# One gelu for two expert slots on ScalarE, in a two-layer trunk with expert retrieval

## The chip, the cores and the metric

The kernel runs on one core of a Trainium2 chip, as one program. The metric is the time of one execution on the device, in microseconds; the figure given is the median of three runs.

## The reference

Two layers over 512 tokens of width 1024. Each layer has a token mixer (eight heads of forgetting attention, a gated spatial mixer, a short gated convolution, one input and one output projection) and then an expert retrieval. For each token, eight heads choose 16 experts each out of 16384, so 128 experts per token:

```python
def chunk(args):
    xc, ec, gc = args
    a = jnp.einsum('chkd,cd->chk', expert_u[ec], xc)
    w = jax.nn.gelu(a) * gc
    return jnp.einsum('chk,chkd->cd', w, expert_v[ec])
```

The row of `expert_u` is multiplied with the token and summed, the gelu of that sum times the gate is the expert's weight, and the weighted rows of `expert_v` are summed into the token. `gc` is a softmax over each head's 16 scores. The result is added to the residual; a final RMSNorm ends the trunk.

## The kernel before

**Slots.** The tokens lie in four tiles of 128 on the partitions. A slot is one expert for each of the 128 tokens of a tile: 128 rows of `uv` (a row of `expert_u` and one of `expert_v`, 8 KB together) gathered by one indirect DMA, 1 MB. A tile has 128 slots in a layer, so 2 x 4 x 128 = 1024 slots in all, numbered n. They pass through a ring (`arena`) of NBUF = 9 places. For slot n:

- POOL waits until the sum of slot n - 9 is done and issues the gather (L842 to L849).
- DVE waits for the landing and makes the dot of the first half with the tile's `h` into `dots` (L1555 to L1559).
- ScalarE waits for the dot, makes its gelu (L1089), times the gate (`wts`, L1093), and the diagonal matrix `diag` with that weight (L1101), after the sum of slot n - 9 has let go of that place.
- TensorE waits for the diagonal and adds diagonal times second half into the PSUM tiles `acc`, four matmuls (L1895), eight records in the profile. For 26 slots of the first tile (`on_vector`, L346: n = 11, 15, ... 111) DVE makes the sum instead, two dots later (L1523), and no diagonal is made.

`dots`, `gelu` and `wts` are small rings of BODY = 9 columns.

**Dense work beside the slots.** The mixer and the query products of later tiles run between the slots. They are written as generators, one for each engine, that yield step by step. Before slot n, TensorE has gone through `due(n)` steps, ScalarE through `due(n - 3)` (ACT_LAG), DVE through `due(n - 3)` and POOL through `due(n - 8)`; `due` comes from weights of the steps and the slots that each pass may use (`pace`, `steps_done`). A pass is one to three tiles of a layer: the first tile alone (before any slot), the second tile, then two tiles, then pairs of tiles for the second layer. So each engine's order is fixed when the program is written, and an engine that waits in a dense step holds its later slots.

**Switches of table.** In attention ScalarE makes an exp of a head's logits (L981) and copies the transposed probabilities (L872). Exp and gelu lie in different tables, and a load (ACT_TABLE_LOAD) stands before the first instruction that needs the other one. The exps of the gates (`gate_exp`, L885) do the same.

**Ends of tiles.** After the dot of the second slot of the next tile DVE waits for all sums of the tile and adds `acc` to `x` (`add_experts`, L1504 to L1515); TensorE starts the next tile's sums after that. The slots' routing (top-k, expert numbers, gates) runs on DVE in pieces between the dots.

In the loop of ScalarE (L1074 to L1102) GROUP is 1: gelu, weight and diagonal are made slot by slot.

Of the kernel before, what the change touches and what calls it, by code (L numbers as in the profile page):

```python
# [8 lines left out]
ACT = mybir.ActivationFunctionType  # L9
# [13 lines left out]
NBUF = 9  # L23
UNITBUF = 3
RING = 4
SIDE = 2
GROUP = 1
WARM_START, WARM_NORM = 12, 3
BODY = 9
ACT_LAG, DVE_LAG, POOL_LAG = 3, 3, 8  # L30
ADD_AT = 1
VEC_LAG = 2
NORM_STEPS = 12
GAP = 10
GATE_STEPS = 6
# [4 lines left out]
P_STEP, PV_STEP, OUT_STEP, AT_STEP, ATT_TAIL = 2, 4, 5, 6, 7  # L40


def trunk_kernel(nc, x_d, norm1_g, w_in, b_forget, sgu_g, w_spatial, b_spatial, conv_w, mix_g, w_out,
# [5 lines left out]
    H = b_forget.shape[1]  # L49
# [14 lines left out]
    SLOTS = PH * K  # L64
    HC = 2
    CHUNKS = PH // HC
# [9 lines left out]
    passes = [(l, tiles) for l in range(L) for tiles in runs[min(l, 1)]]  # L76
    NP = len(passes)
# [12 lines left out]
    inputs = [list(tiles) for _, tiles in passes]  # L90
# [18 lines left out]
    def input_follows(p):  # L109
# [3 lines left out]
    IN = (("G", 0), ("G", 1), ("CC", 0), ("CI", 0), ("CB", 0), ("V", 0), ("V", 1),  # L113
          ("Q", 0), ("Q", 1), ("K", 0), ("K", 1))
# [120 lines left out]
    place, at = {}, 0  # L235
# [11 lines left out]
    def unit_steps(nt):  # L247
        return 2 * nt + 1
# [52 lines left out]
    def pass_steps(p):  # L301
        return len(weights_of[p])
# [6 lines left out]
    def first_slot(p):  # L309
        return first_seq[p] * SLOTS  # L310

    NSLOTS = first_slot(NP)
# [6 lines left out]
    def steps_ahead():  # L319

        return pass_steps(0) - (NQ - 4) * unit_steps(len(passes[0][1])) - tail_steps(0) + TAKE_AT + 2
# [20 lines left out]
    def due(n):  # L342
        return steps_done(n) if n >= 0 else steps_ahead()


    def on_vector(n):  # L346

        return n % 4 == 3 and 8 <= n < SLOTS - 16

    def sums_by_tensor(n):  # L350

# [19 lines left out]
    def routes(n):  # L371

        return [r for r in range(NSLOTS // CS) if 0 <= n - route_at(r)[0] < -(-route_parts(r) // route_at(r)[1])]

    def exp_slot(r):

        a, n = route_at(r)
        return a + (15 if r else 8) // n + 1

    def gates_no(r):  # L380

        return r + 1
# [5 lines left out]
    with ctx:  # L388
# [12 lines left out]
        diag = sb("diag", [P, NBUF, HALF])  # L401
# [18 lines left out]
        identc = sb("identc", [P, HALF])  # L420
# [14 lines left out]
        gate = sb("gate", [P, 2, SLOTS])  # L435
        eidx = sb("eidx", [P, 2, SLOTS], U32)
        dots = sb("dots", [P, BODY])
        gelu = sb("gelu", [P, BODY])
        wts = sb("wts", [P, BODY])
        stat = sb("stat", [P, 112])  # L440
# [20 lines left out]
        for p in range(NP):  # L461
            n, nt, at = len(inputs[p]), len(passes[p][1]), 0
# [29 lines left out]
        for p in range(NP):  # L492
            width = T if p else P * (1 + max(passes[p][1]))
            at = 0 if p else CC * (3 * P * len(inputs[p]) + 2) + (GW + 2 * P) * len(inputs[p])
# [16 lines left out]
        at = 0  # L511
        vals, at = cut(sflat, at, [2 * HC, K])
        kidx, at = cut(sflat, at, [2 * HC, K])
        top, at = cut(sflat, at, [HC, K])
        tidx, at = cut(sflat, at, [HC, K])
        tsel, at = cut(sflat, at, [CS])
        tself, at = cut(sflat, at, [CS])
        epart, at = cut(sflat, at, [2, CS])
# [6 lines left out]
        ss2, r2 = stat[:, 4:6], stat[:, 96:96 + L * TILES]  # L525
# [26 lines left out]
        s_rms = sem("inverse_rms_ready")  # L552
# [19 lines left out]
        s_dot = sem("dot_ready")  # L572
        s_ge = sem("expert_gelu_ready")
        s_wt = sem("expert_weight_ready")
        s_dg = sem("diag_ready")
# [28 lines left out]
        def wait_summed(eng, n):  # L604

            if on_vector(n):
                eng.wait_ge(s_vsum, sums_by_vector(n + 1))
            else:
                eng.wait_ge(s_used, sums_by_tensor(n + 1))
# [38 lines left out]
        roots_before = [3 * p + sum(len(tiles) > 0 for tiles in inputs[:p]) for p in range(NP + 1)]  # L648
# [14 lines left out]
        def advance(work, n, count):  # L663
            for _ in range(n):
                if next(work, None) is None:
                    return
                count[0] += 1
# [187 lines left out]
        def _(act):  # L855
# [26 lines left out]
            def gate_exp(nth, seq, lo, hi):  # L882
                act.wait_ge(s_rms, roots_before[pass_of[seq] + 1])
                act.wait_ge(s_gexp, nth + 1)
                nc.scalar.activation(top[:, lo:hi, :], top[:, lo:hi, :], ACT.Exp, scale=r2[:, seq:seq + 1]).then_inc(s_sc, 1)  # L885
# [185 lines left out]
            nc.scalar.activation(junk16[:, 0:2], ones[:], ACT.Square)  # L1071
            work, count = all_steps(dense, last_norms), [0]
            advance(work, steps_ahead(), count)
            for n in range(0, NSLOTS, GROUP):  # L1074
                seq, j, b = n // SLOTS, n % SLOTS, n % BODY
                for g in range(GROUP):
                    advance(work, due(n + g - ACT_LAG) - count[0], count)
                    for r in routes(n + g):
                        if exp_slot(r) == n + g:
                            gate_exp(gates_no(r), r // CHUNKS, 0 if r else 1, HC)  # L1080
                if n == 0:
                    act.wait_ge(s_gates, 1)
                elif n == K:
                    act.wait_ge(s_gates, gates_no(0) + 1)
                elif j % CS == 0:
                    act.wait_ge(s_gates, gates_no(chunk_no(seq, j // CS)) + 1)
                group = slice(b, b + GROUP)
                act.wait_ge(s_dot, n + GROUP)
                nc.scalar.activation(gelu[:, group], dots[:, group], ACT.Gelu_apprx_tanh,  # L1089
                                     scale=r2[:, seq:seq + 1]).then_inc(s_ge, GROUP)  # L1090
                act.wait_ge(s_ge, n + GROUP)
                for g in range(GROUP):
                    nc.scalar.activation(wts[:, b + g:b + g + 1], gelu[:, b + g:b + g + 1], ACT.Copy,  # L1093
                                         scale=gate[:, seq % 2, j + g:j + g + 1]).then_inc(s_wt, 1)
                if on_vector(n):
                    continue
                act.wait_ge(s_wt, n + GROUP)
                if n >= NBUF:
                    wait_summed(act, n - NBUF)
                for g in range(GROUP):  # L1100
                    nc.scalar.activation(diag[:, (n + g) % NBUF, :], identc[:], ACT.Copy,  # L1101
                                         scale=wts[:, b + g:b + g + 1]).then_inc(s_dg, 1)  # L1102
            advance(work, 10 ** 6, count)
            for t in passes[NP - 1][1]:
                advance(final(t), 10 ** 6, count)
# [2 lines left out]
        def _(dve):  # L1108
# [408 lines left out]
            def add_weighted(n):  # L1517
# [3 lines left out]
                if sums_by_vector(n):  # L1521
                    dve.wait_ge(s_vsum, sums_by_vector(n))
                V.scalar_tensor_tensor(out=x[:, t, :], in0=arena[:, n % NBUF, D:2 * D], scalar=wts[:, n % BODY:n % BODY + 1],  # L1523
                                       in1=x[:, t, :], op0=ALU.mult, op1=ALU.add).then_inc(s_vsum, 1)
# [22 lines left out]
            for n in range(NSLOTS):  # L1547
                seq, j = n // SLOTS, n % SLOTS
                for r in routes(n):
                    if n == route_at(r)[0]:  # L1550
                        plan[r] = routing(passes[0][0] + r // CHUNKS // TILES, r // CHUNKS, r % CHUNKS)
                    for _ in range(route_at(r)[1]):
# [5 lines left out]
                                       op0=ALU.mult, op1=ALU.add,  # L1558
                                       accum_out=dots[:, n % BODY:n % BODY + 1]).then_inc(s_dot, 1)  # L1559
                if n >= VEC_LAG and on_vector(n - VEC_LAG):  # L1560
# [382 lines left out]
```

## Time and profile before

| | |
|---|---|
| median of three runs | 2940.64 us (2939.2 to 2941.06) |
| profiled execution, its own time | 2941.19 us |
| its span | 2939.3 us |
| TensorE matmul busy | 2340.3 us (80%) |
| VectorE (DVE) busy | 2017.8 us (69%) |
| ScalarE (ACT) busy | 1347.4 us (46%) |
| GpSimd (POOL) busy | 1279.9 us (44%) |
| data moved by DMA | 1192.23 MB, of it 1073.81 MB by the gathers' queue |
| granted TensorE clock, mean | 0.821 |

All times of the profile are from one execution. Busy times are those of instructions; register, semaphore and DMA-issuing work is not in them. Matmuls are pipelined and their ends are modelled, so a busy TensorE is not one at its peak. The DMA share is the mean busy share of the sixteen DMA engines; it can be a little over 1, as packets overlap. The flight of a gather is the time from its issue to its landing. A time in a row of the timeline is counted from the start of the span.

### The profile page before, as it was taken

What the parts mean: (1) busy time and instruction counts of PE and PEld (TensorE: products, weight loads), DVE (VectorE), ACT (ScalarE), POOL (GpSimd) and SP (SyncE); (2) the same over time, 40 slices, a digit from 0 to 9 for tenths busy, and PEclk for the clock granted to TensorE, in tenths of its full rate; (3) what the DMA queues carried; (4) which work ended last, traced back from release to release, by engine and by line L of the source; (5) the groups of instructions that cost most, each with busy time, mean ns of one, the idle gap of its engine ahead of it and who ended that gap; (6) DMA issues with size and microseconds to landing.
All of it is one profiled execution on the core that took longest, in us unless ns stands there. A gap on an engine that the chain in (4) does not pass through costs nothing.

```text
span 2939.3 us, 37627 instructions
## 1 busy us (share of the span) xinstructions
PE 2340.3 (80%) x12341; PEld 926.0 (32%) x12350; DVE 2017.8 (69%) x4786; ACT 1347.4 (46%) x3713; POOL 1279.9 (44%) x1063
## 2 busy tenths in 40 slices
PE   9899877898967987787976897888896677666765
PEld 7634344343612342232421343233441111111110
DVE  2778667886378657886458766787547777777544
ACT  2333634954344338634334435853444444444433
POOL 0333344444344434434334433454534555555653
PEclk9999888898968997898977999888897665666566
DMA  9799999999999999999999999999999999999996
GB/s 361 299 352 401 379 410 418 419 420 419 412 419 417 411 417 413 406 417 420 416 416 410 414 414 421 404 398 419 420 420 421 415 421 421 421 411 421 421 421 288
DMA packets 202347, 1192.23 MB, mean 406 GB/s; under 512 B 25384, under 2 KB 38184, under 8 KB 68520
## 3 DMA queue, kind: packets, MB, share of 16 engines
q0 software_dynamic: 147456, 1073.81, 88.6%
q1 hardware_dynamic: 54696, 116.03, 10.5%
q8 instruction: 97, 1.59, 0.2%
q14 instruction: 98, 0.80, 0.1%
HBM read 1187.67 MB, written 2.10 MB: 405 GB/s over the span
## 4 chain that ended last, share of the span: by engine, by line
DMA 46%; PE 29%; DVE 9%; ACT 8%; issue 6%; POOL 2%; SPq 0%; POOLq 0%; DVEq 0%; ACTq 0%
DMA arena<-in_uv,eidx 42%; PE acc L1895 11%; PE bank L1573 7%; DVE arena L1557 5%; PE bank L1821 4%; PE bank L1655 3%; DMA unit<-in_w_in 2%; POOL arena L847 2%; ACT L1089 2%; ACT wts L1093 1%; ACT L981 1%; DMA unit<-in_w_query 1%; ACT gelu L1089 1%; PE bank L1782 1%; ACT diag L1101 1%
## 5 line engine op out<-in xcount | busy, mean ns | idle before, releaser
L847 POOL DMA_INDIRECT arena<-in_uv,eidx x1024 | 1244.9, 1216 | 1467.4 <-PE acc L1895 1187.1
L1895 PE MATMUL acc<-arena,diag 64*64 64x512 f32 x7984 | 1392.8, 785 | 534.6 <-ACT diag L1101 505.4
L1557 DVE CUSTOM_DVE_ANT_0 arena<-arena,h 128x1024 f32<-128x1024 f32 x1024 | 1253.9, 1225 | 732.2 <-DMA arena<-in_uv,eidx 725.2
L1089 ACT ACTIVATE gelu<-dots,stat 128x1 f32<-128x1 f32 x1024 | 299.7, 293 | 1290.0 <-DVE dots L1557 1287.3
L1895 PEld LDWEIGHTS acc<-arena,diag 64*64 64x64 f32 x7984 | 252.8, 157 | 1352.5 <-ACT diag L1101 1174.1
L1101 ACT ACTIVATE diag<-identc,wts 128x64 f32<-128x64 f32 x998 | 347.1, 348 | 32.6
L1093 ACT ACTIVATE wts<-gelu,gate 128x1 f32<-128x1 f32 x1024 | 301.5, 294 | 33.4
L1821 PE MATMUL bank<-h,unit 128*128 128x256 f32 (+1 forms) x1024 | 232.5, 374 | 8.5 <-DMA unit<-in_w_query 8.5
L1821 PEld LDWEIGHTS bank<-h,unit 128*128 128x128 f32 x1024 | 173.0, 198 | 116.7 <-issue 91.0
L1573 PE MATMUL bank<-unit,h 128*128 128x512 f32 (+1 forms) x336 | 138.2, 541 | 0.0
L1655 PE MATMUL bank<-h,unit 128*128 128x256 f32 (+2 forms) x480 | 122.2, 398 | 0.0
L1089 ACT ACT_TABLE_LOAD x89 | 114.2, 1283 | 5.7 <-DVE dots L1557 4.2
L776 POOL TENSOR_TENSOR stat<-stat,neghalf 128x1 f32<-128x1 f32 (+5 forms) x23 | 31.7, 1379 | 184.2 <-DVE stat L1126 177.2
L1655 PEld LDWEIGHTS bank<-h,unit 128*128 128x128 f32 x480 | 79.8, 190 | 61.7 <-issue 43.8
L1573 PE MATMUL bank<-h,unit 128*128 128x256 f32 (+1 forms) x288 | 86.6, 444 | 12.5 <-DMA unit<-in_w_in 12.5
L1573 PEld LDWEIGHTS bank<-unit,h 128*128 128x128 f32 x336 | 58.5, 189 | 83.3 <-issue 80.8
L1557 DVE DVE_READ_ACCUMULATOR2_ANT dots<- 128x1 f32 x1024 | 83.7, 82 | 0.0
L981 ACT ACT_TABLE_LOAD x57 | 73.1, 1283 | 11.8 <-DVE stat L1429 11.0
L1573 PEld LDWEIGHTS bank<-h,unit 128*128 128x128 f32 x288 | 53.8, 198 | 59.8 <-issue 30.3
L872 ACT ACTIVATE region<-bank 128x512 f32<-128x512 f32 (+3 forms) x106 | 48.3, 458 | 37.1 <-PE bank L1821 16.9
L1429 DVE TENSOR_REDUCE stat<-bank 128x1 f32<-128x128 f32 (+3 forms) x64 | 31.1, 486 | 40.8 <-PE bank L1573 26.6
L1573 PEld LDWEIGHTS heads<-v_nat,region 128*128 128x128 f32 x320 | 45.1, 209 | 43.5 <-issue 41.2
(218 smaller groups left out, 1758.7 us busy)
## 6 DMA issues: line engine op xcount, KB each, us to landing
unit<-in_w_in SPq DMA_DIRECT2D x36, 1024.0 KB, 20.6
unit<-in_w_query SPq DMA_DIRECT2D x35, 1024.0 KB, 12.6
arena<-in_uv,eidx POOLq DMA_INDIRECT x1024, 17.2
unit<-in_w_out SPq DMA_DIRECT2D x16, 1024.0 KB, 10.1
arena<-in_w_in SPq DMA_DIRECT2D x8, 1024.0 KB, 9.3
arena<-in_w_query SPq DMA_DIRECT2D x5, 1024.0 KB, 19.8
arena<-in_w_out SPq DMA_DIRECT2D x4, 1024.0 KB, 14.6
x<-in_x SPq DMA_DIRECT2D x4, 512.0 KB, 10.5
```

The costliest lines, as they stand in the source:

```text
L776: nc.gpsimd.tensor_tensor(dst, dst, neghalf[:, 0:dst.shape[1]], ALU.pow).then_inc(s_rms, 1)
L847: nc.gpsimd.indirect_dma_start(arena[:, n % NBUF, :], None, uv, bass.IndirectOffsetOnAxis(ap=eidx[:, seq % 2, j:j + 1], axis=0)).then_inc( ...
L872: is_free(nc.scalar.activation(dst, bank_view(b, dst.shape), func, scale=scale), p, *key)
L981: ins = nc.scalar.activation(prob[p][:, s % 2, 0:W], b[:, 0:W], ACT.Exp, bias=nmax[:, s % 2:s % 2 + 1], accum_out=rsum[:, i * H + h:i * H ...
L1089: nc.scalar.activation(gelu[:, group], dots[:, group], ACT.Gelu_apprx_tanh, scale=r2[:, seq:seq + 1]).then_inc(s_ge, GROUP)
L1093: nc.scalar.activation(wts[:, b + g:b + g + 1], gelu[:, b + g:b + g + 1], ACT.Copy, scale=gate[:, seq % 2, j + g:j + g + 1]).then_inc(s_wt, 1)
L1101: nc.scalar.activation(diag[:, (n + g) % NBUF, :], identc[:], ACT.Copy, scale=wts[:, b + g:b + g + 1]).then_inc(s_dg, 1)
L1557: V.tensor_tensor_reduce(out=uu, in0=uu, in1=h_nat[seq % 3], scale=1.0, scalar=0.0, op0=ALU.mult, op1=ALU.add, accum_out=dots[:, n % BODY: ...
L1573: return nc.tensor.matmul(out, lhsT, rhs, start=start, stop=stop)
L1655: ins = nc.tensor.matmul(b[:, j * width:(j + 1) * width], wc[:, col:col + P], h[:, c, :], start=start, stop=stop, skip_group_check=True)
L1821: ins = nc.tensor.matmul(bs[k][:, j * N:(j + 1) * N], w[:, c, (2 * k + j) * P:(2 * k + j + 1) * P], hT[:, 2 * quarter + c, 0:N], start=(qu ...
L1895: ins = nc.tensor.matmul(acc[rows][cols * HALF:(cols + 1) * HALF, :], diag[own, n % NBUF, :], arena[own, n % NBUF, D + f * 512:D + (f + 1) ...
```

## The change

ScalarE goes through the slots two at a time, for all pairs (`weighed_together` returns True for every n). For a pair n, n + 1 with n even it does the dense steps and gate exps of n (`ready(n)`) and of n + 1 (`ready(n + 1)`), waits for the dot of n + 1, makes one gelu over both columns, then both weights, then the diagonals of those of the two that TensorE sums, each behind a wait for its weight and for the place in the ring. BODY is 10 in place of 9, so that a pair's two columns lie side by side. `attention_steps` and `in_attention` are added but not used. The first gelu has a wait more, for the inverse norms. Other engines' code is unchanged.

```diff
-BODY = 9
+BODY = 10
...
+    def weighed_together(n):
+
+        return True
...
-            for n in range(0, NSLOTS, GROUP):
+            def ready(n):
+                advance(work, due(n - ACT_LAG) - count[0], count)
+                for r in routes(n):
+                    if exp_slot(r) == n:
+                        gate_exp(gates_no(r), r // CHUNKS, 0 if r else 1, HC)
+
+            def weigh(n, many):
+
                 seq, j, b = n // SLOTS, n % SLOTS, n % BODY
...
                 if n == 0:
+                    act.wait_ge(s_rms, roots_before[1])
                     act.wait_ge(s_gates, 1)
...
-                group = slice(b, b + GROUP)
-                act.wait_ge(s_dot, n + GROUP)
+                group = slice(b, b + many)
+                act.wait_ge(s_dot, n + many)
                 nc.scalar.activation(gelu[:, group], dots[:, group], ACT.Gelu_apprx_tanh,
-                                     scale=r2[:, seq:seq + 1]).then_inc(s_ge, GROUP)
...
+                                     scale=r2[:, seq:seq + 1]).then_inc(s_ge, many)
+                act.wait_ge(s_ge, n + many)
+                for m in range(n, n + many):
+                    c = m % BODY
+                    nc.scalar.activation(wts[:, c:c + 1], gelu[:, c:c + 1], ACT.Copy,
+                                         scale=gate[:, seq % 2, m % SLOTS:m % SLOTS + 1]).then_inc(s_wt, 1)
+                for m in range(n, n + many):
+                    c = m % BODY
+                    if on_vector(m):
+                        continue
+                    act.wait_ge(s_wt, m + 1)
+                    if m >= NBUF:
+                        wait_summed(act, m - NBUF)
+                    nc.scalar.activation(diag[:, m % NBUF, :], identc[:], ACT.Copy,
+                                         scale=wts[:, c:c + 1]).then_inc(s_dg, 1)
+
+            for n in range(0, NSLOTS, 2):
+                if weighed_together(n):
+                    ready(n)
+                    ready(n + 1)
+                    weigh(n, 2)
+                else:
+                    for m in (n, n + 1):
+                        ready(m)
+                        weigh(m, 1)
```

## Rows read from the trace of the kernel before

**Rows 1.** The page: busy times, totals of DMA, gathers' queue, chain of waits.
```profile
PE 2340.3 (80%) x12341; PEld 926.0 (32%) x12350; DVE 2017.8 (69%) x4786; ACT 1347.4 (46%) x3713; POOL 1279.9 (44%) x1063
...
DMA packets 202347, 1192.23 MB, mean 406 GB/s; under 512 B 25384, under 2 KB 38184, under 8 KB 68520
...
q0 software_dynamic: 147456, 1073.81, 88.6%
...
DMA 46%; PE 29%; DVE 9%; ACT 8%; issue 6%; POOL 2%; SPq 0%; POOLq 0%; DVEq 0%; ACTq 0%
```

**Rows 2.** Stretches: length, busy PE, PEld, DVE, ACT, POOL, clock, DMA share, GB/s.
```profile
320.00:340.00 20.00, 15.63 (x93) 6.37 (x92) 18.85 (x52) 14.61 (x31) 9.11 (x8) 0.82 0.98 396
340.00:360.00 20.00, 14.95 (x74) 7.02 (x73) 13.41 (x29) 19.32 (x40) 6.41 (x6) 0.75 0.95 366
360.00:380.00 20.00, 15.45 (x79) 7.33 (x80) 19.25 (x42) 12.17 (x35) 10.69 (x10) 0.74 0.93 345
180.00:300.00 120.00, 120.00 (x466) 50.63 (x465) 86.31 (x189) 41.04 (x128) 44.18 (x38) 1.00 1.00 393
400.00:2900.00 2500.00, 1962.71 (x10379) 720.17 (x10388) 1737.05 (x4092) 1177.19 (x3265) 1149.14 (x937) 0.80 1.01 416
2800.00:2900.00 100.00, 68.68 (x320) 10.74 (x312) 49.15 (x80) 37.46 (x120) 57.90 (x40) 0.65 1.01 421
```

**Rows 3.** The gathers' line L847, whole span; its last row is the flight.
```profile
L847 POOL DMA_INDIRECT arena<-in_uv,eidx x1024: 932/947/1997, 93.4 to 2905.3; - x171
...
DMA to landing us min/median/max: 5.5/17.2/26.6
```

**Rows 4.** Timeline, 2800 to 2812 us: start, length, instruction, idle time before it.
```profile
2802.28 1.23 DVE L1557 CUSTOM_DVE_ANT_0 arena<-arena,h 128x1024 f32<-128x1024 f32 x1 [1.25 <-DMA arena<-in_uv,eidx]
...
2803.55 0.29 ACT L1089 ACTIVATE gelu<-dots,stat 128x1 f32<-128x1 f32 x1 [1.48 <-DVE dots L1557]
...
2804.60 1.98 PE L1895 MATMUL acc<-arena,diag 64*64 64x512 f32 x8 [0.50 <-ACT diag L1101]
2804.76 1.23 DVE L1557 CUSTOM_DVE_ANT_0 arena<-arena,h 128x1024 f32<-128x1024 f32 x1 [1.25 <-DMA arena<-in_uv,eidx]
...
2807.39 1.91 POOL L847 DMA_INDIRECT arena<-in_uv,eidx  x1 [0.59 <-issue]
```

**Rows 5.** The gathers' line, 2400 to 2800 us.
```profile
DMA to landing us min/median/max: 14.0/17.3/19.1
```

**Rows 6.** The gathers' line, 180 to 300 us.
```profile
DMA to landing us min/median/max: 6.1/8.6/10.0
```

**Rows 7.** Waits, 140 to 300 us: total, times, longest.
```profile
PE acc L1895 <- ACT diag L1101: 7.6, 3, 3.4
```

**Rows 8.** Groups of ScalarE, 300 to 385 us: count, busy, mean ns, idle before.
```profile
L981 ACT ACT_TABLE_LOAD x8 | 10.3, 1283 | 0.1
L1089 ACT ACT_TABLE_LOAD x8 | 10.3, 1283 | 0.1
...
L1089 ACT ACTIVATE gelu<-dots,stat 128x1 f32<-128x1 f32 x27 | 7.8, 290 | 16.5 <-DVE dots L1557 16.4
```

**Rows 9.** The gathers' line, 1940 to 1960 us.
```profile
DMA to landing us min/median/max: 8.5/10.1/11.4
```

**Rows 10.** Timeline, 2274 to 2285 us, the end of a tile.
```profile
2276.99 1.83 PE L1895 MATMUL acc<-arena,diag 64*64 64x512 f32 x8 [0.50 <-ACT diag L1101]
...
2280.90 0.68 DVE L1511 TENSOR_TENSOR x<-acc,x 64x512 f32<-64x512 f32 x1
```

**Rows 11.** Timeline, 2914 to 2927 us, the last slots.
```profile
2914.92 1.09 PE L1895 MATMUL acc<-arena,diag 64*64 64x512 f32 x8 [0.94 <-ACT diag L1101]
...
2923.71 0.29 ACT L1089 ACTIVATE gelu<-dots,stat 128x1 f32<-128x1 f32 x1 [1.47 <-DVE dots L1557]
...
2924.36 0.35 ACT L1101 ACTIVATE diag<-identc,wts 128x64 f32<-128x64 f32 x1
...
2924.76 1.98 PE L1895 MATMUL acc<-arena,diag 64*64 64x512 f32 x8 [0.48 <-ACT diag L1101]
...
2926.81 0.68 DVE L1511 TENSOR_TENSOR x<-acc,x 64x512 f32<-64x512 f32 x1 [3.14 <-PE acc L1895]
```

More of the change, by code:

```diff
@@ L26 @@
 SIDE = 2
-GROUP = 1
 WARM_START, WARM_NORM = 12, 3
-BODY = 9
+BODY = 10
 ACT_LAG, DVE_LAG, POOL_LAG = 3, 3, 8
@@ L348, in on_vector, with attention_steps, in_attention @@
         return n % 4 == 3 and 8 <= n < SLOTS - 16
+    def attention_steps(p):
+        nt, ni = len(passes[p][1]), len(inputs[p])
+        ahead = NORM_STEPS + 2 * ni + GAP + ni + unit_steps(ni) * len(IN) if ni else GATE_STEPS + GAP
+        return ahead + 4, ahead + 4 + 3 * (nt * H + ATT_TAIL)
+    def in_attention(n):
+        done, at = due(n - ACT_LAG), 0
+        for p in range(NP):
+            a, b = attention_steps(p)
+            if at + a < done <= at + b:
+                return True
+            at += pass_steps(p)
+        return False
+    def weighed_together(n):
+        return True
     def sums_by_tensor(n):
@@ L1073, in _ @@
             advance(work, steps_ahead(), count)
-            for n in range(0, NSLOTS, GROUP):
-                seq, j, b = n // SLOTS, n % SLOTS, n % BODY
[L1076 to L1080, printed above, removed]
+            def ready(n):
[4 more added lines that the diff above has]
+            def weigh(n, many):
+                seq, j, b = n // SLOTS, n % SLOTS, n % BODY
                 if n == 0:
+                    act.wait_ge(s_rms, roots_before[1])
                     act.wait_ge(s_gates, 1)
@@ L1086, in _ @@
                     act.wait_ge(s_gates, gates_no(chunk_no(seq, j // CS)) + 1)
-                group = slice(b, b + GROUP)
-                act.wait_ge(s_dot, n + GROUP)
+                group = slice(b, b + many)
+                act.wait_ge(s_dot, n + many)
                 nc.scalar.activation(gelu[:, group], dots[:, group], ACT.Gelu_apprx_tanh,
-                                     scale=r2[:, seq:seq + 1]).then_inc(s_ge, GROUP)
[L1091 to L1102, printed above, removed]
+                                     scale=r2[:, seq:seq + 1]).then_inc(s_ge, many)
[22 more added lines that the diff above has]
+                        weigh(m, 1)
             advance(work, 10 ** 6, count)
```

## The prediction

> **What bounds the kernel now.** I read the head of the page first. DVE is 69% busy, ScalarE 46%, TensorE 80% (an overstatement, its ends are modelled), while the software queue of the gathers alone fills 88.6% of the sixteen DMA engines' time and the chain of waits gives DMA 46% [rows 1]. Then the stretches: from 400 to 2900 us the DMA share is 1.01 at 416 GB/s, and in the last quiet stretch, where nothing but gathers runs, 421 GB/s, which I take as the rate of a full queue [rows 2]. All 1192.23 MB at 421 GB/s are 2832 us of the 2939.3 us span. The other 107 us are mostly the start before the first gather and the tail after the last; the middle of the kernel has only a few holes. That is the first thing to see: over nearly the whole span a faster compute engine buys nothing, and a slower one costs nothing either until the DMA queue runs dry.
>
> How far from dry it is, the gathers' own line tells. Issue to landing is 17.2 us in the median and 5.5 us at the least [rows 3]. The least is a gather that found the queue empty, so a gather that took 17.2 us stood about 11.7 us behind others. In the quiet stretch, dots start 2.48 us apart (2802.28, 2804.76); from a dot's start, 2802.28, to the end of its sum, 4.60 + 1.98 = 2806.58, are 4.3 us, and POOL issues the slot's next gather about 0.8 us later, at 2807.4 [rows 4]. Flight 17.2, hold 4.3 and wait 0.8 make 22.3 us, nine slots of 2.48. The nine-slot ring is closed by the DMA rate: whatever is added to the hold comes off the queueing part of the flight, as long as there is some.
>
> **Part 1, the gelu of a pair.** 1024 gelus of 0.29 us [rows 4] become 512; a 128x2 gelu should cost what a 128x1 one costs, since nearly all of it is fixed (a diagonal with 64 columns takes 0.35 us [rows 11]). That frees 512 x 0.29 = 148 us of ScalarE, which waits for dots in the quiet stretch anyway, 1.48 us a slot [rows 4]. On the path: nothing there.
>
> **Part 2, the hold.** The even slot of a pair now waits for the odd one's dot: 2.48 us, plus one more weight (0.33 us from one start to the next, half of the way from gelu to diagonal in [rows 11]), so about +2.8 us. The odd one's diagonal comes after two weights and the even one's diagonal: +0.33 + 0.35 = +0.7 us; its sum also stands behind the even one's on TensorE, up to 1.98 us, so +0.7 to +2.2 us (the old start was 0.05 us after the diagonal). The mean over a pair is about +2 us. In the quiet stretch that turns a flight of 17.3 into about 15, still some 9 us above an empty queue (the least there is 14.0) [rows 5]. Cost 0. If the cover were gone, each 2 us of extra hold would cost 2/9 = 0.2 us a slot.
>
> Where TensorE runs late the added wait is hidden by another cover. From 180 to 300 us TensorE is busy for all 120 us at the full clock and the flights are short, 8.6 us in the median [rows 2, 6], so here the queue could not absorb 2.8 us for free. But in all of 140 to 300 us TensorE waited for a diagonal three times, 7.6 us in total [rows 7]: the diagonals lie there before it comes to them. Half-way through a pair it still has a sum and a dense step to do, so I cost this stretch at 0; if the cover were half gone, the 38 gathers of that stretch at 0.2 us each would be +8, and for half of them +4, which I keep as the upper end.
>
> **Part 3, ScalarE's dense work of two slots ahead of the gelu.** A dense step that was behind the even gelu is now ahead of it. Behind the waiting gelu stand both weights and both diagonals; for them wait TensorE's sums, DVE's weighted adds (slots 11, 15 to 111 by fours, always the odd one of its pair, read two dots later) and through them POOL. The dense step of slot n+1 needs what TensorE did for slot n-2 (lag 3), which TensorE finishes without this pair's diagonals, so no new loop closes; TensorE has two dense steps and a sum in hand meanwhile.
>
> It helps in one place. From 320 to 380 us the rate sinks to 396, 366 and 345 GB/s, with ScalarE 19.32 of 20 us busy in the middle one [rows 2]. Against 421 GB/s that is (25 + 55 + 76) x 20 / 421 = 7.4 us of lost DMA time. There ScalarE switches tables 8 times to exp and 8 times back, 1283 ns each, for 27 gelus [rows 8]. With pairs the 8 exps lie in some 6 pairs, so about 4 loads go (5.1 us), and 13 gelus (3.8 us): 9 us less of ScalarE's work. But the windows to both sides of the middle one have DVE at 18.85 and 19.25 us, and its work stays, and even slots are held longer just where flights are shortest. Bounds: -7.4 (the whole loss back) to +3 (27 slots between 300 and 385 us, half of them limited by the ring at 0.2 us). I take a third of the loss, -2.5, since one of the three windows has ScalarE as its busiest engine.
>
> The Trainium skill (ScalarE: Activation LUTs, "What ACT_TABLE_LOAD costs") puts a drain of about 1380 ns on top of each 1283 ns load. This trace shows the 1283 ns and not the drain: 8 loads have 0.1 us of idle time before them in all [rows 8]. By the page the four loads would be worth 10.6 us and not 5.1, and the stage nearer -7, which is rival B below; the row decides for the smaller.
>
> **Part 4, the other thin places.** Flights fall to 8.5 us at 1941 to 1960 us, where a tile ends [rows 9]; I allow for three more places like it. Adding experts waits for the last sum of a tile, but also for the dot two slots on: at 2280.90 it starts at that dot's end, 2.1 us after the last sum ended at 2278.82 [rows 10]. Delays of about 2 us are just covered there. With 2 to 2.8 us off a flight of 8.5 us, 5.7 to 6.5 us are left, at the edge of an empty queue. I charge +1.0 for all these places together, between 0 (the queue just holds) and +8 (2 us at each of four).
>
> **Part 5, the tail.** The last pair has nothing to hide behind. Before: last gelu at 2923.71, diagonal at 2924.36, sum from 2924.76 to 2926.74, DVE adds at 2926.81 [rows 11]. After: both weights, then slot 1022's diagonal ready at 2925.04; two sums of 1.98 us end at 2929.05, +2.3 us. With the full clock (a sum in 1.09 us, as at 2914.92) the end is 2927.27, +0.5 us. Both levels occur in the last 15 us; I take +2.0, since the last sum ran at the lower one and the wait ahead of a pair is longer than ahead of a slot. [...]
>
> **Sum.** -2.5 + 1.0 + 2.0 + 0 = +0.5 us on the profiled execution (2941.19 us by its own time, 2939.3 us of span, so 1.9 us lie around the span). It ran 0.55 us above the median of 2940.64; the forecast is that median + 0.5, about 2941.1 us.
>
> **Rivals.** A: *the ring becomes the bound in the thin places.* The mechanism is the even slot's +2.8 us; it decides wherever flights are within 2.8 us of the empty queue's 5.5 to 6. For it: the 8.6 us median from 180 to 300 us, and the 5.5 us that is the least of all. Against it: TensorE's lateness there. Price: +4 (part 2), +3 (part 3), half of +8 (part 4) and +2 in the tail, together +13: 2954 us. With a third of each it is +6: from +6 on it counts as slower. B: *ScalarE was what starved the queue in the attention of the second tile.* Then the 7.4 us come back whole, and with +0.5 in the tail it is -6.9: 2933.7 us. For it: 19.32 of 20 us. Against: DVE is as full beside it. C: *ScalarE's dense block stalls the diagonals,* because a copy waits for TensorE ahead of the even gelu. It costs as A does, in the same places, and is counted with it. That the pairs aren't formed can't be: the choice is a constant true.
>
> **Chances.** The forecast 0.66 (own range 2935 to 2947), A with C 0.20, B 0.14. About 0.2%, 5.9 us, is what a measurement of this kernel tells from no change. Faster by more 0.14, within 0.66, slower 0.20. The range, 2934 to 2949 us, leaves out the far end of A and of B.
>
> **What would show it.** Right: 512 gelus, near 0.29 us; flights in the quiet stretch about 2 us shorter with 421 GB/s unchanged; sums in bursts of two; fewer table loads, mostly between 320 and 380 us, with a rate there of 370 to 400; the last DVE add 0.5 to 2.3 us later after the last dot. Wrong: a rate below 410 in stretches that now have 416 or more, TensorE waiting for diagonals between 180 and 300 us, or flights near 5.5 us in long rows; in the other direction, 320 to 380 us at 415 GB/s.

## The result: slower by 0.29%

The changed kernel takes 2951.69 us in the median of five runs (2947.05 to 2952.68), the kernel before 2940.64 us in five runs of the same chip (2939.2 to 2941.14). The ratio is 1.0029, with a 95% interval of 1.0019 to 1.0040, so about 8.5 us more (5.6 to 11.8); the two medians of five lie 11.05 us apart, inside that interval, and the text goes by the ratio. The forecast of 2941.1 us and its range up to 2949 us both miss. The profiled execution took 2948.10 us with a span of 2946.3 us, against 2941.19 and 2939.3 us before: the two profiles account for 7.0 us. Two of the five runs lie at 2947 to 2948 us and three at 2952 us; the profile is of the lower kind, and what the upper ones lose besides is not in it.

The page after, its busy times, totals, queue and chain, against [rows 1]:

```profile
PE 2237.9 (76%) x12350; PEld 948.5 (32%) x12350; DVE 2013.6 (68%) x4786; ACT 1033.4 (35%) x3191; POOL 1219.6 (41%) x1063
...
DMA packets 202347, 1192.23 MB, mean 405 GB/s; under 512 B 25384, under 2 KB 38184, under 8 KB 68520
...
q0 software_dynamic: 147456, 1073.81, 88.5%
...
DMA 40%; PE 20%; DVE 8%; issue 4%; ACT 4%; POOL 1%; POOLq 0%; ACTq 0%; DVEq 0%
...
L1111 ACT ACTIVATE gelu<-dots,stat 128x2 f32<-128x2 f32 x512 | 151.0, 295 | 1459.9 <-DVE dots L1591 1458.8
L1125 ACT ACTIVATE diag<-identc,wts 128x64 f32<-128x64 f32 x998 | 286.2, 332 | 0.0
```

ScalarE gave up 314 us of busy time, twice what the 512 missing gelus account for: instructions that now follow each other without a wait between them overlap (last section), and there are ten table loads fewer, 12.8 us. None of it shows in the span. The bytes are the same, and so is the queue's share. The windows after, with the columns of [rows 2]:

```profile
320.00:340.00 20.00, 15.07 (x87) 7.07 (x84) 13.00 (x39) 8.93 (x21) 6.34 (x6) 0.91 0.99 407
340.00:360.00 20.00, 18.53 (x84) 7.37 (x83) 16.36 (x37) 17.60 (x41) 8.58 (x7) 0.67 0.98 376
360.00:380.00 20.00, 15.05 (x89) 6.59 (x88) 18.17 (x39) 9.20 (x27) 9.62 (x9) 0.76 0.94 354
180.00:300.00 120.00, 120.00 (x468) 49.56 (x466) 84.61 (x185) 31.95 (x110) 44.84 (x37) 1.00 0.99 382
2800.00:2900.00 100.00, 56.37 (x324) 12.97 (x320) 49.06 (x81) 25.05 (x100) 46.80 (x41) 0.76 1.01 420
```

The attention of the second tile, 320 to 380 us, is a little better than before and the quiet stretch unchanged. The stretch from 180 to 300 us, in which TensorE is busy all the time in both kernels, moves 382 GB/s where it moved 393.

Where the loss arises is seen best by laying the ends of the dots, slot by slot, beside those of the kernel before. The table is worked out from the DVE dot rows of the traces of each kernel (us later than before at the end of slot n's dot, each from the start of its own span). Each column is one execution: the table shows at which slot a step arises, but a difference of 1 or 2 us at the last slot is within what separates two runs of one kernel (2939.3 to 2945.1 us in the 33 runs of before beside E1 to E4), and E10 starts 1.4 us late before anything differs.

| slot | after | E1: single to 17 | E2: pairs to 17 | E6: pair 0 | E11: pair 14 | E8: pairs 64-127 | E7: 600-655 | E10: 128-191 |
|---|---|---|---|---|---|---|---|---|
| 0 | 0.5 | -0.3 | -0.5 | -0.3 | -0.3 | 0.2 | -0.2 | 1.4 |
| 12 | 2.7 | -0.3 | 1.6 | 2.3 | -0.2 | 0.2 | -0.2 | 1.4 |
| 36 | 5.9 | 1.0 | 4.4 | 2.2 | 2.0 | 0.1 | 0.8 | 1.3 |
| 80 | 3.3 | -3.2 | 4.4 | 2.2 | 2.0 | -5.8 | 0.8 | 1.3 |
| 128 | 5.9 | -1.7 | 4.9 | 1.9 | 1.5 | -0.2 | 2.0 | 1.1 |
| 144 | 10.2 | 2.5 | 4.9 | 1.9 | 1.5 | 0.9 | 2.0 | 10.6 |
| 192 | 6.2 | -1.2 | 5.4 | 1.8 | 2.3 | -0.4 | 1.7 | 9.6 |
| 592 | 5.9 | -0.9 | 5.8 | 1.5 | 2.2 | -0.8 | 1.4 | 8.5 |
| 640 | 11.4 | 6.9 | 5.2 | 1.1 | 1.7 | -1.2 | 8.8 | 8.0 |
| 672 | 9.6 | 2.0 | 5.0 | 0.6 | 1.7 | -1.7 | 7.7 | 8.0 |
| 1023 | 6.9 | 2.1 | 5.4 | 0.7 | 1.8 | -1.5 | 6.2 | 7.9 |

The changed kernel is 5.9 us late at slot 36 and keeps that through the whole first half; it gains some in the first attention (slots 64 to 127), loses it again, and loses about 5 us more from slot 600 to 640. Some of that comes back: 9.6 us at slot 672 are 6.9 at the last, with all slots paired. Both places have their rows.

**The start.** Waits of TensorE's matmuls for diagonals from 100 to 200 us (total, times, longest), before:

```profile
PE acc L1895 <- ACT diag L1101: 10.2, 6, 3.4
```

and after:

```profile
PE acc L1929 <- ACT diag L1125: 15.6, 4, 5.8
```

The waits are fewer and 5.4 us longer in sum, close to the shift of slot 36. One of them close up: the timeline around slot 14, before (columns as in [rows 4]),

```profile
154.22 0.08 DVE L1557 DVE_READ_ACCUMULATOR2_ANT dots<- 128x1 f32 x1
154.34 0.29 ACT L1089 ACTIVATE gelu<-dots,stat 128x1 f32<-128x1 f32 x1 [4.02 <-DVE dots L1557]
154.99 0.35 ACT L1101 ACTIVATE diag<-identc,wts 128x64 f32<-128x64 f32 x1
...
155.39 1.98 PE L1895 MATMUL acc<-arena,diag 64*64 64x512 f32 x8 [3.04 <-ACT diag L1101]
```

and with the pair (E2, where only the first 18 slots are paired):

```profile
155.82 0.08 DVE L1591 DVE_READ_ACCUMULATOR2_ANT dots<- 128x1 f32 x1
...
158.21 0.08 DVE L1591 DVE_READ_ACCUMULATOR2_ANT dots<- 128x1 f32 x1
158.39 0.29 ACT L1111 ACTIVATE gelu<-dots,stat 128x2 f32<-128x2 f32 x1 [6.12 <-DVE dots L1591]
159.10 0.33 ACT L1125 ACTIVATE diag<-identc,wts 128x64 f32<-128x64 f32 x1
...
159.49 1.98 PE L1929 MATMUL acc<-arena,diag 64*64 64x512 f32 x8 [3.71 <-ACT diag L1125]
```

Slot 14's dot is done at 155.90, but its gelu waits for slot 15's, at 158.29, and TensorE stands idle for both. From the dot's end to the sum's start it was 1.09 us before and is 3.59 us now: 2.5 us, the 2.39 us between two dots and the odd weight. Idle TensorE time here is not made up, because from about 160 to 320 us TensorE is busy without a gap: the gathers of slots 27 to 69 (every third one compared, 177 to 315 us) are all issued 5.9 us later than before.

**The late attention.** Waits of ScalarE's exps for DVE's row maxima from 1895 to 1960 us, before:

```profile
ACT L981 <- DVE stat L1429: 2.3, 4, 0.8
```

after:

```profile
ACT L1000 <- DVE stat L1463: 13.3, 5, 3.2
```

The rate falls in the same stretch. Windows before:

```profile
1900.00:1920.00 20.00, 15.74 (x97) 5.67 (x99) 16.78 (x44) 15.53 (x35) 9.12 (x9) 0.91 1.01 422
1920.00:1940.00 20.00, 13.70 (x69) 4.70 (x73) 13.28 (x25) 13.22 (x31) 7.84 (x6) 0.74 1.01 421
```

after:

```profile
1900.00:1920.00 20.00, 15.52 (x70) 3.94 (x66) 14.50 (x38) 11.95 (x30) 8.56 (x7) 0.74 0.98 385
1920.00:1940.00 20.00, 15.95 (x90) 5.64 (x86) 14.03 (x34) 12.57 (x33) 9.54 (x7) 0.83 0.93 365
```

Against 421 GB/s that is (36 + 56) x 20 / 421 = 4.4 us of lost DMA time, about what is lost there.

And ScalarE's timeline around one of them, after:

```profile
1904.99 0.57 ACT L1125 ACTIVATE diag<-identc,wts 128x64 f32<-128x64 f32 x2
1908.30 1.28 ACT L1000 ACT_TABLE_LOAD   x1 [2.75 <-DVE stat L1463]
1910.18 0.69 ACT L1000 ACTIVATE region<-bank,stat 128x512 f32<-128x512 f32 x1 [0.60 <-PE bank L1759]
1910.77 0.19 ACT L1000 ACTIVATION_READ_ACCUMULATOR region<-bank,stat 128x1 f32 x1
1912.02 0.60 ACT L891 ACTIVATE region<-bank 128x512 f32<-128x512 f32 x1 [1.05 <-PE heads L1607]
1912.63 1.28 ACT L1111 ACT_TABLE_LOAD   x1
1913.92 0.29 ACT L1111 ACTIVATE gelu<-dots,stat 128x2 f32<-128x2 f32 x1
```

ScalarE is idle three times for 4.4 us with a gelu queued behind, because the dense steps of the odd slot now stand ahead of it: 8.4 us from the last diagonal's end to the next gelu. Before, a gelu with its diagonal stood between the exp of a head and the copy, and three more between the copy and the next exp; in that time DVE and TensorE got ready what ScalarE needs next, and its longest wait for row maxima was 0.8 us.

### The profile page after: what moved, and what is told of

The parts are those of the page before. It is cut to its first block, busy times and chain, and to the rows that moved or that the text cites. A ratio compares the mean times of both kernels' runs of the same rounds, so it can differ in the third digit from the quotient of the medians.

```text
span 2946.3 us, 37590 instructions
## 1 busy us (share of the span) xinstructions
PE 2237.9 (76%) x12350; PEld 948.5 (32%) x12350; DVE 2013.6 (68%) x4786; ACT 1033.4 (35%) x3191; POOL 1219.6 (41%) x1063
## 4 chain that ended last, share of the span: by engine, by line
DMA 40%; PE 20%; DVE 8%; issue 4%; ACT 4%; POOL 1%; POOLq 0%; ACTq 0%; DVEq 0%
DMA arena<-in_uv,eidx 38%; PE acc L1929 10%; DVE arena L1591 5%; PE bank L1855 5%; PE bank L1607 3%; DMA unit<-in_w_in 2%; ACT L1111 1%; PE bank L1689 1%; ACT diag L1125 1%; ACT gelu L1111 1%; PE heads L1607 1%; POOL arena L866 1%; ACT wts L1116 0%; PE bank L1759 0%; DVE small L1247 0%
## 5 line engine op out<-in xcount | busy, mean ns | idle before, releaser
L866 POOL DMA_INDIRECT arena<-in_uv,eidx x1024 | 1184.2, 1156 | 1555.1 <-PE acc L1929 1323.8
L1929 PE MATMUL acc<-arena,diag 64*64 64x512 f32 x7984 | 1288.3, 750 | 660.6 <-ACT diag L1125 637.1
L1929 PEld LDWEIGHTS acc<-arena,diag 64*64 64x64 f32 x7984 | 273.5, 154 | 1359.6 <-ACT diag L1125 1029.3
L1111 ACT ACTIVATE gelu<-dots,stat 128x2 f32<-128x2 f32 x512 | 151.0, 295 | 1459.9 <-DVE dots L1591 1458.8
L1125 ACT ACTIVATE diag<-identc,wts 128x64 f32<-128x64 f32 x998 | 286.2, 332 | 0.0
L1116 ACT ACTIVATE wts<-gelu,gate 128x1 f32<-128x1 f32 x1024 | 245.6, 286 | 16.6
L1816 PE MATMUL bank<-unit,h 128*128 128x256 f32 x224 | 57.6, 401 | 0.0
```

The source lines that it names most:

```text
L866: nc.gpsimd.indirect_dma_start(arena[:, n % NBUF, :], None, uv, bass.IndirectOffsetOnAxis(ap=eidx[:, seq % 2, j:j + 1], axis=0)).then_inc( ...
L1116: nc.scalar.activation(wts[:, c:c + 1], gelu[:, c:c + 1], ACT.Copy, scale=gate[:, seq % 2, m % SLOTS:m % SLOTS + 1]).then_inc(s_wt, 1)
L1125: nc.scalar.activation(diag[:, m % NBUF, :], identc[:], ACT.Copy, scale=wts[:, c:c + 1]).then_inc(s_dg, 1)
L1816: ins = nc.tensor.matmul(bs[f][:, i * COLS:(i + 1) * COLS], hT[:, 2 * half + c, i * P:(i + 1) * P], w[:, c, f * COLS:(f + 1) * COLS], star ...
L1929: ins = nc.tensor.matmul(acc[rows][cols * HALF:(cols + 1) * HALF, :], diag[own, n % NBUF, :], arena[own, n % NBUF, D + f * 512:D + (f + 1) ...
```

## Experiments

Most experiments are the changed kernel with another choice of the slots that are paired; the rest run one by one. E3, E7 and E10 pair no gelu and change only the order of the dense work. Each was timed 11 times, beside 33 runs of the kernel before on its chip (one of those beside E5 to E8 took 6631.76 us; it moves their median by 0.1 us). Those have medians of 2942.12 us (E1 to E4), 2941.93 us (E5 to E8) and 2942.05 us (E9 to E12). 0.001 of ratio is 2.9 us.

The theories are S, the start: TensorE waits for diagonals just before its full stretch. D: dense steps of the odd slot hold up the even gelu. R: the ring of nine slots becomes the bound wherever slots are paired (rival A).

**E1, the first 18 slots single; E2, only they paired.**

```diff
 def weighed_together(n):
-    return True
+    return n >= 18   # E1
+    return n < 18    # E2
```

> Slots 0 to 17 one by one, pairs from slot 18 on. Theory S (start): the loss arises in the first 18 slots, where TensorE's dense chain is the critical path and stands behind the sums of slots 0 and 14, whose diagonals wait for the next dot; expected: the dots from slot 36 on stand within 0.5 us of the kernel before (with all pairs they are 5.9 us late), and the span is 5 to 6 us below that of all pairs, 2940 to 2942 us. Theory R (ring): the longer hold of even slots thins the gathers' queue wherever flights are short, from 180 us on; expected: less than 2 us of the loss goes, the span stays at 2944 to 2947 us.

> The reverse: pairs for slots 0 to 17 only, one by one after. Theory S: dots from slot 36 on 5 to 6 us late, and these stay to the end, as nothing later has slack to give back: 2945 to 2947 us. Theory R: nine pairs cost at most 9 x 2.8 / 9 = 2.8 us, 2941 to 2943 us.

E1: 2943.83 us (2940.42 to 2946.55), ratio 1.0005 (0.9996 to 1.0015). E2: 2947.47 us (2945.97 to 2948.82), ratio 1.0019 (1.0010 to 1.0028). In E2 the dots are 4.4 us late at slot 36 and 5.4 us at the last. Nine pairs of 512 carry +5.6 us, two thirds of the loss; the other 503 carry +1.5 us, and zero is within their interval. S holds for the greater part. It had foretold dots within 0.5 us at slot 36 for E1, which has +1.0 there against -0.3 at slot 12: pairs from slot 18 on cost another 1.3 us just before TensorE's full stretch. Its median of 2943.83 us also lies above the 2940 to 2942 that S gave.

**E3, the dense work of two slots ahead, but each slot with its own gelu.** It separates the order of the dense work from the wait for the second dot.

```diff
-                    weigh(n, 2)
+                    weigh(n, 1)
+                    weigh(n + 1, 1)
```

> ScalarE does the dense work of both slots first, as in the pairs, but then a gelu, weight and diagonal for each slot on its own, so that no slot waits for the next one's dot. If the wait for the second dot costs the time (S and R): within 1.5 us of the kernel before. If the dense work ahead of the even gelu costs it (theory D; slot 4's diagonal was 11.5 us late in the pairs, behind a dense copy): 2945 us or more, as with pairs.

2947.31 us (2940.83 to 2952.52), ratio 1.0015 (1.0006 to 1.0024). At the start its dots are on time (+0.7 us at slot 36), so the wait for the second dot makes the start's loss. Later the profile, which is of the second longest of its eleven runs, shows it +9.0 us at slot 160, +12.8 at slot 640 and +9.8 at the end, without any common gelu. What the order of the dense work alone costs is the 0.0015 of the ratio, 4.4 us.

**E4, pairs from slot 768 on**, where only gathers run.

```diff
-    return True
+    return n >= 768
```

> Pairs only from slot 768 on (the last two tiles, from 2270 us), where gathers stand about 17 us in flight. S: no change up to the last dot, the end +0.1 us as with all pairs: 2940 to 2942 us. R: 0 to +1 us as well. If the run-to-run spread of all pairs (2947 to 2953 us) comes from this stretch, the spread shows here.

2943.55 us (2940.82 to 2947.20), ratio 1.0007 (0.9998 to 1.0016). The median is 1.4 us above that of before, more than was expected and not told from nothing; the spread is 6.4 us against 5.7 of before, so it doesn't come from here. In the profile the last dot ends 0.3 us earlier than before. Here the ring absorbs the pairs, as the prediction had it. The 768 slots that run one by one are a check of another kind: their dots differ from before by -0.3 us in the median, so BODY of 10 and the added wait cost nothing.

**E5, single at the start and from slot 600 to 655.**

```diff
-    return True
+    return n >= 18 and not 600 <= n < 656
```

> Pairs everywhere except slots 0 to 17 and 600 to 655. If the loss has just two places, the start and the end of the fifth tile's attention (theory S with D), both are gone and what pairs save in the first attention stays: dots at slot 672 are 1 to 3 us earlier than in the kernel before, the end too: 2937 to 2939 us in the profiled execution. If the thinner queue (R) costs time elsewhere, the end is not earlier than before.

2941.50 us (2938.03 to 2945.35), ratio 0.9997 (0.9988 to 1.0007). The rise at slots 600 to 672 is gone (+1.5 us at 608, +1.4 at 656), and the waits for row maxima from 1895 to 1960 us are down to 2.9 us in five. Of the 1.0029, nothing measurable is left. But the forecast for the profiled execution, 2937 to 2939 us with dots 1 to 3 us early at slot 672, missed: it took 2943.49 us, and its dots are +0.4 us there. They were 5.7 us early at slot 88 and 7.8 us late at slot 144, so a third place, slots 128 to 144, took more than the gain of the first attention in this run (see E10). By its own terms E5 thus leaves R open; E9 tests it.

**E6, pair 0 alone; E11, pair 14 alone.** Which waits make the start's loss.

```diff
-    return True
+    return n == 0    # E6
+    return n == 14   # E11
```

> Only slots 0 and 1 are a pair. Theory S: slot 0's sum is about 3 us later (its diagonal waits for the second dot and a table load more or less), TensorE's dense steps behind it too, and 2 to 3 us of that are left at slot 36 and at the end: 2942.5 to 2944 us. If the start has slack at slot 0 and only slot 14 counts: no change, within 0.5 us.

> Only slots 14 and 15 are a pair. Slot 14's diagonal waits for slot 15's dot (2.4 us later in the kernel before) and TensorE, which waits for it, starts its long dense stretch behind it. Theory S: dots from slot 36 on 2 to 3 us late. If only the pair 0, 1 counts at the start: within 0.5 us.

E6: 2943.51 us (2941.64 to 2944.95), ratio 1.0007 (0.9998 to 1.0016); E11: 2943.50 us (2941.51 to 2946.00), ratio 1.0003 (0.9994 to 1.0012). By the times neither is told from before. By the traces each has its step, one pair and no more: +2.3 us from slot 12 on in E6 (2.2 at slot 36), +2.0 us at slot 36 in E11 with nothing before slot 14. Together that is 4.2 of the 4.4 us of E2. E6 keeps only 0.7 us of its step at the last dot and E11 1.8, where E2 has 5.4; why E2 keeps all of it was not looked into.

**E7, the dense work of two ahead from 600 to 655 only, each with its own gelu; E10, the same from 128 to 191.**

```diff
-    return True
+    return False
...
+                elif 600 <= n < 656:     # E7;  128 <= n < 192 in E10
+                    ready(n)
+                    ready(n + 1)
+                    weigh(n, 1)
+                    weigh(n + 1, 1)
```

> The kernel before, but between slots 600 and 655 ScalarE does the dense work of two slots ahead of the even one's gelu; each slot keeps its own gelu. Theory D (ScalarE waits in the dense work for DVE's row maxima and TensorE, with two slots' weights behind it): ScalarE's waits for the row maxima between 1895 and 1960 us go from 2.3 us to 10 us or more, and 3 to 5 us are lost at slot 672 and stay: 2943 to 2945 us. If it is the wait for the second dot: no change.

> The kernel before, with ScalarE's dense work of two slots ahead of the even gelu in slots 128 to 191 only (the attention of the third and fourth tile), each slot with its own gelu. Theory D says that this place costs too: with two-slot dense work and single gelus everywhere the dots were 8 us late at slot 144 and stayed so. Expected: 5 to 8 us later at slot 160, most of it still there at the end, 2944 to 2948 us. If the 8 us there were that kernel's start: no change.

E7: 2949.43 us (2946.31 to 2952.51), ratio 1.0024 (1.0015 to 1.0034), nearly the loss of the whole change, from 28 pairs of slots without one common gelu. Its dots go from +1.4 us at slot 592 to +8.8 at 640 and +7.7 at 672, more than the 3 to 5 us expected, and the time is above the 2943 to 2945 us. Theory D has its sign, ScalarE's waits of more than 10 us. Its waits from 1895 to 1960 us show the mechanism:

```profile
ACT L1000 <- DVE stat L1468: 10.6, 6, 2.9
```

E10: 2944.58 us (2940.59 to 2948.55), ratio 1.0004 (0.9995 to 1.0013), not told from before; but its profiled execution, at 2948.20 us one of its longest, has +1.1 us at slot 128 and +10.6 at slot 144. Its windows there,

```profile
540.00:560.00 20.00, 17.35 (x90) 6.48 (x82) 12.42 (x35) 16.23 (x37) 8.03 (x7) 0.76 0.94 366
560.00:580.00 20.00, 19.50 (x93) 7.68 (x94) 12.46 (x23) 14.59 (x31) 7.65 (x7) 0.67 0.83 299
```

stand against these of before:

```profile
540.00:560.00 20.00, 15.49 (x104) 6.43 (x107) 15.76 (x36) 19.26 (x43) 8.97 (x8) 1.00 1.01 421
560.00:580.00 20.00, 18.24 (x90) 6.39 (x88) 12.94 (x29) 17.79 (x38) 8.42 (x7) 0.74 1.01 415
```

DMA idles with ScalarE less busy than before: it waits, it isn't loaded. But most other runs of E10 (2940.59 to 2944.64) are too short to have lost that much, so if D acts here, it does so in some runs and hardly in others. It may be something else: E12 loses 3.6 us at the same slots with its dense work in the old order. The changed kernel's own profile has +10.2 us at slot 144 and is back at +5.2 at slot 160.

**E8, pairs in the first attention only.**

```diff
-    return True
+    return 64 <= n < 128
```

> Pairs only in slots 64 to 127, the attention of the second tile and what follows. In the kernel with single slots at the start the dots there were up to 4.7 us earlier. If that gain is the pairs' own (fewer table loads for ScalarE): dots 2 to 4 us earlier at slot 88 and 1 to 2 us at slot 192 and at the end, 2938 to 2939.5 us. If it came from elsewhere: no change.

2939.09 us (2937.47 to 2944.36), ratio 0.9993 (0.9984 to 1.0003). Dots are up to 5.8 us earlier (slot 80; at slot 88, 5.3 where 2 to 4 were expected), back to -0.2 at slot 96, and end at -1.5. From 320 to 380 us its windows are

```profile
320.00:340.00 20.00, 15.07 (x83) 6.10 (x86) 18.56 (x52) 12.55 (x30) 7.40 (x6) 0.74 1.00 399
340.00:360.00 20.00, 15.28 (x98) 7.36 (x94) 19.12 (x40) 18.11 (x42) 9.47 (x8) 0.91 0.98 379
360.00:380.00 20.00, 20.00 (x100) 10.04 (x99) 17.82 (x39) 6.44 (x25) 11.92 (x10) 0.74 1.00 399
```

ScalarE is relieved. The lead goes after these windows, from -5.3 us at slot 91 to -0.3 at slot 94 (395 to 403 us), with the DMA at 416 to 420 GB/s; at 397.49 us DVE waits 2.55 us for a landing. The gather issued at 390.53 had waited 3.36 us for a sum of TensorE, which is busy without a gap from 360 to 391 us. That TensorE takes the lead back is read from these rows and was not tested. It is the fastest median of all kernels run, and its interval includes no change.

**E9, pairs from 192 to 599 and from 656 on; E12, those and 64 to 127.**

```diff
-    return True
+    return 192 <= n < 600 or n >= 656                       # E9
+    return 64 <= n < 128 or 192 <= n < 600 or n >= 656      # E12
```

> Pairs in all the stretches that none of the named places touches: slots 192 to 599 and 656 to 1023, three quarters of all. Every even slot there is held about 2.8 us longer and the gathers' median flight falls from 17.2 to about 15 us. Theory R (the thinner queue costs time) expects part of the loss here, 2 us or more at the end. Without it (S and D only): dots at slot 1023 within 1 us of the kernel before, 2939 to 2942 us.

> Pairs everywhere but in slots 0 to 63, 128 to 191 and 600 to 655. If S and D name all the places that cost, this keeps the gain of slots 64 to 127 (1 to 1.5 us at the end) and loses nothing: 2937.5 to 2939.5 us in the profiled execution, a median 1 to 2.5 us below the kernel before, at the edge of what can be told.

E9: 2943.79 us (2941.22 to 2946.20), ratio 1.0005 (0.9995 to 1.0014). Three quarters of the slots are paired and the flights shorter, yet the dots are 1.9 us late at slot 192 (of which 1.7 were there at slot 0, before anything is paired) and 1.6 us at the last. Its gathers, over the whole span:

```profile
DMA to landing us min/median/max: 5.3/15.1/23.3
```

The median is 2.1 us less than in [rows 3], and it cost nothing that can be told. R falls for these slots. In the others it has no support: from 177 to 315 us the shift of the changed kernel doesn't grow, and from slot 592 to 640 it grows by 5.5 us where E3, with no pair's hold, has 5.4. E12: 2940.36 us (2937.92 to 2945.21), ratio 0.9995 (0.9986 to 1.0004). The gain of E8 isn't told from nothing here either; its profiled execution, the longest of its eleven, went from +0.9 at slot 128 to +4.5 at slot 144 although those slots run one by one. So that place loses time in some runs without D and with no pair in it (E8, with the same pairs ahead of it, has +0.9 us there); why is open. No version was found that clearly beats the kernel before.

## Why the prediction was wrong

**What bounds the kernel, and the ring: right.** The added hold of two slots comes off the queueing part of the flight. Gathers from 2400 to 2800 us after, against [rows 5]:

```profile
DMA to landing us min/median/max: 11.4/15.5/17.5
```

The median is 1.8 us shorter (forecast about 2), at 420 GB/s against 421. E4 and E9 confirm it with pairs only in such stretches.

**Part 1, the gelu of a pair: right.** 295 ns against 290, 512 of them, nothing on the path.

**Part 2, the step that failed.** "So I cost this stretch at 0" rested on [rows 7], three waits for diagonals of 7.6 us in 140 to 300 us. I read them as few. They are not spread over the stretch: they are its first 16 us (in the timeline of before, sums that start at 145.87, 150.37 and 155.39 us, the last two after waiting 3.41 and 3.04 us), just ahead of the stretch to 320 us in which TensorE doesn't idle. There TensorE in program order is the bound and not the queue, so what a diagonal comes later there is nearly all kept: 2.5 us at slot 14's sum in E2, and 2.0 at slot 36 in E11. The cover that I named, TensorE's lateness, begins only at 160 us. And the start before 140 us, with its own waits of this kind, I didn't price: TensorE waited 1.83 us for slot 0's diagonal before (its sum at 107.00 us) and 4.73 us after (at 110.42). The forecast was 0, with +4 as the upper end; the start cost +5.6 us (E2), pair 0 with 2.2 and pair 14 with 2.0 us of it at slot 36. Inside the stretch the pairs cost nothing, as said: the gathers are 5.9 us late at 177 us and at 315 us.

**Part 3, the dense work ahead: mis-sized on one side and missed on the other.** The gain was there: in the changed kernel 407, 376 and 354 GB/s, so (14 + 45 + 67) x 20 / 421 = 6.0 us lost instead of 7.4; in E8 (22 + 42 + 22) x 20 / 421 = 4.1 us. The forecast of -2.5 lies between -1.4 and -3.3, and -1.5 us of it reaches E8's last dot. The table loads from 300 to 385 us, after:

```profile
L1000 ACT ACT_TABLE_LOAD x6 | 7.7, 1283 | 1.5 <-DVE stat L1463 1.4
L1111 ACT ACT_TABLE_LOAD x6 | 7.7, 1283 | 0.8 <-DVE dots L1591 0.6
```

Four fewer than in [rows 8], as forecast. The Trainium skill (ScalarE: Activation LUTs, "What ACT_TABLE_LOAD costs") would have had a drain beside each; the idle time ahead of these twelve is 2.3 us in all, 2.0 of it waits for DVE, so the row still decides.

"No new loop closes" was wrong. It compared the dense step of slot n+1 with TensorE's slot n-2 only, and left out DVE: an exp needs the row maxima, which DVE makes between its dots. With the exp of the odd slot ahead of the even gelu, ScalarE waits for DVE there, the gelu waits behind it, and TensorE's sum waits for the gelu. In the first attention (slots 64 to 127), this didn't outweigh the relief; in the late one it did. The late one has wider rows (exps of 512 columns against 256), but that this is why was not tested. Alone it costs 0.0024 of ratio or 7.1 us (E7); between E1 and E5 it is 0.0008 or 2.4 us, with intervals that overlap. This is rival C. I had the mechanism, gave it one sentence, and counted it with A, which acts elsewhere.

**Part 4, the thin places: right as far as told.** From 1895 to 1960 us the flights were 7.6 us at the least and 9.8 in the median, still above the 5.5 of an empty queue, and from 600 to 655 the loss has another cause (E7 and E3 have no pair's hold). E9 with its ends of tiles loses nothing that can be told.

**Part 5, the tail: mis-sized by the clock's level.** Forecast +2.0, measured +0.07 us in the profiled execution: both kernels take 15.7 us from the last dot to the end of the span. The timeline of the last slots, after, against [rows 11]:

```profile
2926.87 3.64 PE L1929 MATMUL acc<-arena,diag 64*64 64x512 f32 x16 [2.97 <-ACT diag L1125]
...
2930.53 0.08 DVE L1591 DVE_READ_ACCUMULATOR2_ANT dots<- 128x1 f32 x1
2930.70 0.29 ACT L1111 ACTIVATE gelu<-dots,stat 128x2 f32<-128x2 f32 x1 [3.65 <-DVE dots L1591]
2931.03 0.48 ACT L1116 ACTIVATE wts<-gelu,gate 128x1 f32<-128x1 f32 x2
2931.42 0.57 ACT L1125 ACTIVATE diag<-identc,wts 128x64 f32<-128x64 f32 x2
2931.80 1.95 PE L1929 MATMUL acc<-arena,diag 64*64 64x512 f32 x16 [1.29 <-ACT diag L1125]
...
2933.82 0.68 DVE L1545 TENSOR_TENSOR x<-acc,x 64x512 f32<-64x512 f32 x1 [3.21 <-PE acc L1929]
```

Two sums took 1.95 us at the full clock, where I had put 2 x 1.98 at the lower level. The pair ahead took 3.64 us, so it could have gone the other way, and in two traces it did. Six profiled kernels end with a pair: four take 15.7 us from the last dot to the end (the changed kernel, E1, E4, E9), E12 takes 17.1 and E5 17.5, where the last two sums took 3.33 and 3.69 us. So +0.5 and +2.3 bounded it nearly, and which of them a run gets was luck; that the wait ahead of a pair is longer, my reason for the lower level, decided nothing.

**The rivals and the sum.** With what was measured the sum reads: start +5.6, late attention +2.4 (E1 against E5), first attention -1.5, tail 0.1: +6.6, against 7.0 in the profiles and 8.5 by the ratio. Only the first term is clear of noise, and the terms are from different chips, so that they add up is no proof. A's amount (+6 to +13) came true without its mechanism; B is excluded, the rate from 320 to 380 us didn't reach 415. Of what would have shown it wrong, one sign spoke: a rate below 410 where it had been 416 or more, 385 and 365 GB/s from 1900 to 1940 us for 422 and 421. "TensorE waiting for diagonals between 180 and 300 us" stayed silent, there are none in either kernel; those waits grew from 100 to 160 us, where the prediction named no sign.

**Still open.** Why runs of kernels with dense work ahead fall into two groups some 4 us apart (E7: 2946.3 to 2947.5 and 2949.4 to 2952.5; the changed kernel alike). The profiles of E5, E10 and E12 suggest the slots 128 to 144, where each lost time and where all were among the longer runs; it was not shown, as an unprofiled run has no trace.

## What to carry to other kernels

A transfer queue that is full over 95% of the span covers a delay only where it is the bound: look for the stretches in which an in-order engine is busy without a gap, and count each wait at the edge of one in full, however few they are. When work of a later step is moved ahead of an earlier step's result on one engine, list every engine that the moved instructions wait for, and not only the one that the result goes to. Of a loss spread over 512 pairs on paper, nine carried two thirds: run it by stretches, and lay the progress of the loop beside the old one, slot by slot.

## What was unexpected of the hardware

TensorE's granted clock rose with the pairs: from 0.65 to 0.76 in the quiet stretch ([rows 2] and the windows above), and over the run from 0.821 to 0.855, a larger share of its time at 2.4 GHz. The same stretch has 0.74 in E4 and 0.73 in E9, which are paired there, and 0.64 in E2 and 0.65 in E3, which have a gelu for each slot. What it did before: with single slots a sum of 8 records began after idle times like the 0.50 us of [rows 4]; with pairs a burst of 16 begins after 1.3 to 3.0 us of idle time. The Trainium skill (TensorE: Matmul & The Clock Gate, "Why this matters for your kernels") warns of long idle gaps between bursts of matmuls. The idle times here are at most about as long as those it names, so this trace doesn't speak against it; but it can't be read as "the wider the gap, the lower the clock": here the gaps grew and the clock rose. Why it rose was not tested.

On ScalarE, two weights one right after the other took 0.48 us together and two diagonals 0.57 us (rows at 2931.03 and 2931.42), against 0.29 and 0.35 us for one: the second of a kind adds about 0.2 us. The prediction had put 0.33 and 0.35 us for it.
